# One block of w_in ahead of the layer's barrier, evictions with the norm's factor, and x's last slices stored singly

### What is the reference?

```
xn   = x * rsqrt(mean(x * x) + EPS) * norm_mix          # per token, times a gain per feature
proj = xn @ w_in                                        # split into u, q, k, v, qi, ki, wi, gl
...                                                     # S5 state space, sparse attention, gates
x = x + merged @ w_out
x = x + (silu(gate) * up) @ w_ffn_down                  # gate, up = rmsnorm(x, norm_ffn) @ w_ffn_up
```

### Which lines change?

One block, block 2 (units 4 and 5), is multiplied ahead of the barrier that opens its layer, from xg, by a new function that both the preamble and the end of layer 0 call. In the preamble TensorE waits for the single slices of xg (two new semaphores count them). After the barrier come blocks 1, 3 and 4, all from xg; blocks 1 to 4 are all evicted by VectorE with the norm's factor, as blocks 1 and 2 were before. SP asks for the units in the order 4, 5, 2, 3, 6, 7; in the preamble unit 4 is asked for between x's second and third part. VectorE makes xn and its low parts in turn instead of all xn first. ScalarE makes the high halves of units 10 and 11 ahead of its first exponential, VectorE their low halves ahead of the formulas, followed by the eviction of block 4. In the last layer, x's slices 12 to 15 are stored one by one.

```diff
+        def first_block(pe, layer, gained):
+            for u in (4, 5):
+                pe.wait_ge(u_in[u], 16 * (G_END // 6 * layer + 1))
+                for k in range(8):
+                    kk = 8 * (u - 4) + k
+                    gained(kk)
+                    nc.tensor.matmul(main[2][:, 0:T], ring[:, u, k * P:(k + 1) * P], xg[:, kk, :], start=kk == 0, stop=kk == NT - 1)
...
+                load_x(0)
+                load_x(1)
+                load(4)
+                load_x(2)
+                load_x(3)
                 sp.dma_start(consts[:, 0:4 * P], d["consts"][:, 0:4 * P]).then_inc(consts_in, 16)
+                for u in (5, 2, 3):
+                    load(u)
                 sp.dma_start(consts[:, 4 * P:NCONST], d["consts"][:, 4 * P:NCONST]).then_inc(consts_rest, 16)
+                for u in (6, 7):
+                    load(u)
...
+                first_block(pe, 0, gained)
...
-                                for u in range(2, 8):
+                                for u in (4, 5, 2, 3, 6, 7):
                                     prefetch(u)
-                            store_x(3)
+                            if layer < DEPTH - 1:
+                                store_x(3)
+                                continue
+                            for k in range(12, NT):
+                                sp.wait_ge(resid, 2 * NT + k + 1)
+                                sp.dma_start(o["x"][:, k, :], x[:, k, :]).then_inc(x_out, 16)
                             continue
...
                         if k0 + n == 8:
-                            m.then_inc(units, 1)
+                            m.then_inc(units, 3 if u == 3 else 1)
...
-                        unit_part(2 * f + c, f, c, xg if f < 3 else xn, xh, xl, 0, 8, c == 0, c == 1, made)
+                        unit_part(2 * f + c, f, c, xg if f < 5 else xn, xh, xl, 0, 8, c == 0, c == 1, made)
...
                     mm(side[3][:, 0:T], ones, sum_sq, start=True, stop=True).then_inc(sq_used, 1)
-                    w_in_blocks(1, 2)
-                    for c in range(2):
-                        w_in_unit(3, c, x_made)
-                    w_in_blocks(4, 1)
+                    w_in_blocks(1, 1)
+                    w_in_blocks(3, 2)
                     for c in range(2):
                         w_in_unit(5, c, x_split)
...
+                    if layer < DEPTH - 1:
+                        pe.wait_ge(bank_free[2], (SEQ_UP + 4 * HF + 2 * NT) // 4 + 1)
+                        first_block(pe, layer + 1, lambda k: pe.wait_ge(x_gained, k + 1))
...
                         af(xh[:, k, :], xn[:, k, :], ACT.Copy).then_inc(xh_ready, 1)
+                    highs_to(11)
                     act.wait_ge(params_in, 80)
...
-                    for f in range(3, 10):
+                    for f in range(5, 10):
                         evac_one(f)
...
-                    for k in range(NT):
-                        tt(xn[:, k, :], xg[:, k, :], rs[:, 0, :], ALU.mult).then_inc(xn_ready, 1)
-                    for k in range(NT):
-                        split_low(k)
-                    for f in range(1, 3):
+                    def gather_block(f):
                         dve.wait_ge(units, 2 * f + 2)
-                        tt(proj[:, f, :], main[f][:, 0:T], rs[:, 0, :], ALU.mult).then_inc(bank_free[f], 1)
+                        tt(proj[:, f, :], main[f % 4][:, 0:T], rs[:, 0, :], ALU.mult).then_inc(bank_free[f % 4], 1)
+                    for k in range(NT + 2):
+                        if k < NT:
+                            tt(xn[:, k, :], xg[:, k, :], rs[:, 0, :], ALU.mult).then_inc(xn_ready, 1)
+                        if k >= 2:
+                            split_low(k - 2)
+                    for f in range(1, 4):
+                        gather_block(f)
...
-                    lows_to(8)
+                    lows_to(11)
+                    gather_block(4)
                     dve.wait_ge(trig_ready, 4)
```

More of the change, by code:

```diff
@@ L414, in build @@
         qroped = sem("qroped")
+        x_gained, x_gained_act = sem("x_gained"), sem("x_gained_by_act")
         vt_ready, v_copied, kvn_ready, kvn_copied = sem("vt_ready"), sem("v_copied"), sem("kvn_ready"), sem("kvn_copied")
@@ L444, in _, with load_x, load, gained @@
             def _(sp):
-                for p in range(4):
+                def load_x(p):
                     sp.dma_start(x[:, 4 * p:4 * p + 4, :], d["x"][:, 4 * p:4 * p + 4, :]).then_inc(x_part[p], 16)
+                def load(u):
+                    sp.dma_start(ring[:, u % 6, :], d["w_in"][0, u - 2]).then_inc(u_in[u % 6], 16)
+                load_x(0)
[3 more added lines that the diff above has]
+                load_x(3)
                 sp.dma_start(consts[:, 0:4 * P], d["consts"][:, 0:4 * P]).then_inc(consts_in, 16)
-                for u in range(2, 4):
-                    sp.dma_start(ring[:, u, :], d["w_in"][0, u - 2]).then_inc(u_in[u], 16)
+                for u in (5, 2, 3):
+                    load(u)
                 sp.dma_start(consts[:, 4 * P:NCONST], d["consts"][:, 4 * P:NCONST]).then_inc(consts_rest, 16)
-                for u in range(4, 8):
-                    sp.dma_start(ring[:, u % 6, :], d["w_in"][0, u - 2]).then_inc(u_in[u % 6], 16)
+                for u in (6, 7):
+                    load(u)
+            @block.tensor
+            def _(pe):
+                def gained(k):
+                    if 8 <= k < 12:
+                        pe.wait_ge(x_gained_act, k - 7)
+                    else:
+                        pe.wait_ge(x_gained, k + 1 if k < 8 else k - 3)
+                first_block(pe, 0, gained)
             @block.scalar
@@ L463, in _ @@
                         for k in range(4 + 2 * p, 6 + 2 * p):
-                            nc.scalar.activation(xg[:, k, :], x[:, k, :], ACT.Copy, scale=gn[:, 0, k:k + 1])
+                            nc.scalar.activation(xg[:, k, :], x[:, k, :], ACT.Copy, scale=gn[:, 0, k:k + 1]).then_inc(x_gained_act, 1)
                 act.wait_ge(sq_ready, 4)
@@ L484, in _ @@
                     for k in range(4 * p, 4 * p + 4):
-                        tsc(xg[:, k, :], x[:, k, :], gn[:, 0, k:k + 1], None, ALU.mult)
+                        tsc(xg[:, k, :], x[:, k, :], gn[:, 0, k:k + 1], None, ALU.mult).then_inc(x_gained, 1)
                     if p == 1:
@@ L597, in _ @@
                     if layer == DEPTH - 1:
-                        sp.wait_ge(x_out, 64 * DEPTH)
+                        sp.wait_ge(x_out, 64 * DEPTH + 48)
                     sp.wait_ge(stored, 48)
@@ L645, in w_in_piece @@
                         unit_part(2 * f + c, f, c, xn, xh, xl, k0 % 8, n, c == 0, c == 1)
-                    def x_made(k):
-                        pe.wait_ge(xn_ready, k + 1)
                     def x_split(k):
@@ L1095, in _ @@
                     af(disc[:, 5, :], disc[:, 6, :], ACT.Sin).then_inc(trig_ready, 1)
-                    for f in range(3, 10):
+                    for f in range(5, 10):
                         evac_one(f)
                     act.drain()
-                    act.wait_ge(bank_free[1], 4)
-                    act.wait_ge(bank_free[2], 3)
+                    for bank in range(4):
+                        act.wait_ge(bank_free[bank], 4 if bank < 2 else 3)
                     act.sem_inc(proj_copied, 10)
```

### What does the profiler show before the change?

How to read it: one execution, slowest core, us unless ns; L and a number is a source line. 1 busy time by engine, 2 the same in 40 slices (tenths; PEclk the granted TensorE clock), 3 DMA queues, 4 the chain that set the end, 5 groups by cost and what they waited for, 6 DMA issues and landing times. The chain is left out here.

```text
span 3039.8 us, 58606 instructions
## 1 busy us (share of the span) xinstructions
PE 2994.0 (98%) x23480; PEld 2852.2 (94%) x23480; DVE 1965.2 (65%) x3141; ACT 1247.8 (41%) x1767; POOL 253.3 (8%) x239
## 2 busy tenths in 40 slices
PE   8999999999999999999999999999999999999999
PEld 7988888999999999999988888889999999999999
DVE  7559888577655545555575697885776565455653
ACT  4443333544554333334344422344445443333332
POOL 4320000400000000000043200013000000000000
PEclk9999999999999999999999999999999999999999
DMA  7547444745655655556555473447556555555564
GB/s 253 164 145 203 145 141 145 243 167 178 196 185 182 199 172 174 185 181 206 187 194 167 149 204 126 143 163 230 170 177 199 182 183 198 167 181 181 185 205 135
DMA packets 150191, 546.45 MB, mean 180 GB/s; under 512 B 19824, under 2 KB 25072, under 8 KB 149520
## 3 DMA queue, kind: packets, MB, share of 16 engines
q1 hardware_dynamic: 137296, 507.40, 50.0%
q0 software_dynamic: 12096, 35.67, 4.6%
q10 hardware_dynamic: 640, 1.16, 0.1%
HBM read 536.95 MB, written 7.21 MB: 179 GB/s over the span
## 5 line engine op out<-in xcount | busy, mean ns | idle before, releaser
L1790 DVE TENSOR_TENSOR w_ffn_low<-ring_ffn,w_ffn_high 128x1024 fp32r<-128x1024 f32 (+1 forms) x480 | 638.8, 1332 | 456.0 <-ACT w_ffn_high L1300 456.0
L1300 ACT ACTIVATE w_ffn_high<-ring_ffn 128x1024 fp32r<-128x1024 f32 (+1 forms) x480 | 547.9, 1142 | 641.8 <-PE main L1013 640.9
L1011 PE MATMUL main<-x_ffn_high,w_ffn_high 128*128 128x264 f32 x2816 | 792.1, 281 | 0.0
L1013 PE MATMUL main<-x_ffn_high,w_ffn_low 128*128 128x264 f32 x2816 | 791.7, 281 | 0.0
L1012 PE MATMUL main<-x_ffn_low,w_ffn_high 128*128 128x264 f32 x2816 | 791.7, 281 | 0.0
L1011 PEld LDWEIGHTS main<-x_ffn_high,w_ffn_high 128*128 128x128 f32 x2816 | 526.8, 187 | 0.1
L1012 PEld LDWEIGHTS main<-x_ffn_low,w_ffn_high 128*128 128x128 f32 x2816 | 526.8, 187 | 0.1
L1013 PEld LDWEIGHTS main<-x_ffn_high,w_ffn_low 128*128 128x128 f32 x2816 | 526.8, 187 | 0.0
L1013 PE MATMUL main<-hidden_high,w_ffn_low 128*128 128x264 f32 x1408 | 395.8, 281 | 0.0
L1011 PE MATMUL main<-hidden_high,w_ffn_high 128*128 128x264 f32 x1408 | 395.8, 281 | 0.0
L1012 PE MATMUL main<-hidden_low,w_ffn_high 128*128 128x264 f32 x1408 | 395.8, 281 | 0.0
(11 more groups left out here) (373 smaller groups left out, 4767.7 us busy)
## 6 DMA issues: line engine op xcount, KB each, us to landing
ring_ffn<-in_w_up SPq DMA_DIRECT2D x352, 512.0 KB, 3.2
ring<-in_w_in SPq DMA_DIRECT2D x260, 512.0 KB, 3.4
ring_ffn<-in_w_down SPq DMA_DIRECT2D x128, 704.0 KB, 4.1
ring<-in_w_br SPq DMA_DIRECT2D x64, 512.0 KB, 3.9
ring<-in_w_out SPq DMA_DIRECT2D x64, 512.0 KB, 3.1
w_low<-in_w_in POOLq DMA_DIRECT2D x20, 512.0 KB, 6.9
ring<-in_w_glu SPq DMA_DIRECT2D x16, 512.0 KB, 3.7
out_x<-x SPq DMA_DIRECT2D x8, 528.0 KB, 5.9
```

The source lines that it names most:

```text
L1011: mm(out, wfh[:, slot, w], high[:, kk, :], start=kk == 0, stop=False)
L1013: m = mm(out, wfl[:, slot, w], high[:, kk, :], start=False, stop=kk == chunks * kts - 1)
L1300: af(wfh[:, s, 0:cols], ring_ffn[:, s, 0:cols], ACT.Copy).then_inc(high_ready, 1)
L1790: tt(wfl[:, s, 0:cols], ring_ffn[:, s, 0:cols], wfh[:, s, 0:cols].bitcast(F32), ALU.subtract).then_inc(low_ready, 1)
```

### How fast was the old version?

| | us |
|---|---|
| median of 3 runs | 3043.86 |
| range of the runs | 3041.05 to 3045.55 |
| profiled execution | 3041.63 |
| its span, first to last instruction | 3039.8 |
| TensorE busy | 2994.0 (98%) |
| VectorE busy | 1965.2 (65%) |
| ScalarE busy | 1247.8 (41%) |
| GpSimd busy | 253.3 (8%) |

### What was expected?

TensorE, busy 98% of the span, was taken as the bound, with VectorE's chain the next limit. Layer 0 3.2 + 0.2, layer 1 5.3 + 0.2, end -0.8 gave +8.1 on 3041.63: 3049.7 us; range 3045 to 3058.

### Faster or slower?

The edit hardly moved the run time (+0.34%).

The changed kernel takes 3053.14 us in the median of 13 runs (3049.67 to 3060.26), the kernel before 3042.1 beside it (13 runs, 3041.0 to 3045.93). The ratio is 1.0034 with a 95% interval of 1.0027 to 1.0041: slower by some 10 us, where +8.1 was forecast. The profiled execution took 3054.39 (span 3052.6), 12.8 more than that of before.

What follows compares the result with a forecast made beforehand.

Steps and rivals of the forecast that it cites:

- The barrier: Head of each layer: TensorE arrives last after the ahead block, so L655 starts 4.2 us later in layer 0, 5.3 in layer 1.
- VectorE's chain: After the barrier: TensorE stands 7.6 us for unit 12's low half; block 7 starts 3.2 us later in layer 0, 5.3 in layer 1.
- a cover that is lost: Each layer's head: formulas start after block 4, not beside blocks 3 and 4; one 5.83 us block beside 12.2 us of them.
- the eviction that waits for block 4: VectorE, each head: block 4's eviction waits for that block's end (40.6 us in layer 0), with formulas and later low halves behind it.
- The clock: Block 6, after the stall: lower TensorE clock costs 0 to 0.4 us a layer, taken as 0.2.
- The forecast wait ahead of block 7: TensorE, ahead of block 7: idle of about 1 us for unit 14's low half.
- The last slices: Kernel's end: storing x's last slices singly gains 0.4 to 1.0 us, taken as 0.8.
- The sum: Whole kernel: 3.2 + 0.2 + 5.3 + 0.2 - 0.8 = +8.1 us.
- the chain hides: Rival, both heads: low halves come in time and TensorE keeps what it saves, 10.1 us faster, 3033.8; chance 8%.
- The first barrier is cheap: Rival, layer 0's head: L655 starts at 16.2 and the clock loses nothing, +4.9 us, 3048.8; chance 22%.
- the half-clock rival: Rival, ahead block: half clock throughout, L655 at 23.3 in layer 0, 1.0 more in layer 1; +13.4 us, 3057.3; chance 12%.

Runs made afterwards that it cites:

- the first experiment: Changed kernel with ScalarE's first exponential ahead of units 10 and 11's high halves, block 4's eviction behind the formulas, low halves paired among products and powers: 3033.58 us, ratio 0.9968.

### Why was the prediction right?

*The barrier.* Forecast: L655 4.2 and 5.3 later. Measured: 2.9 and 5.28 (1535.32 - 1525.53 less the 4.5 that layer 1 began with). Layer 1 is exact, and TensorE coming last does cost the 1.55 that VectorE's lead cost, 1.53 and 1.57. In layer 0 the ahead block took 8.85, 1.6 beyond its 7.28 in layer 1, where 2.8 were taken. Both kernels meet this start at a granted 1.00; it stays a loss that only durations show.

*VectorE's chain.* From L686 to the end of unit 12's low half 35.0 were forecast for both layers; measured 52.58 - 17.73 = 34.85 and 1570.95 - 1535.32 = 35.63, so block 6 starts 0.7 and, net of the 4.5, 4.8 later than before (forecast 1.9 and 4.0). The stall is 7.17 and 7.67 for 7.6. Adding to the chain lengthens the stall one to one, breaking it up removes it: this step is shown, by two experiments in opposite directions.

The prediction's picture of a cover that is lost needs one correction: from the sum of squares on, the chain is about as long as before. In layer 0 it took 50.03 - 14.81 = 35.22 before and 34.85 after, in layer 1 34.02 (the row below, of before) and 35.63.

```profile
1558.37 2.40 DVE L1355 TENSOR_TENSOR w_low<-ring,w_in_high 128x1024 fp32r<-128x1024 f32 x2
```

What changed is TensorE's work beside it: from L655 to the end of block 5 it was 37.27 and 36.26, and from L686 it is 27.87 and 28.15. The chain used to fit under that work with 2.0 and 2.2 to spare.

*What starts the chain.* The prediction put it down to the eviction that waits for block 4. That link is wrong as a sole cause. In after the formulas wait for nothing but the work ahead of them on VectorE, the angles behind ScalarE's late exponential (2.34 in layer 0, 3.31 in layer 1) and two low halves; block 4 ends at about the same moment, 39.4. Each of the two gates was taken away alone, and each time block 6 came no more than 0.7 us earlier; with both gone, in the first experiment, the first formula came 2.8 earlier. The prediction's numbers had shown the tie (41.4 against 40.6), its words chose one side.

*The clock.* This term was mis-sized: 0.2 a layer, 1.2 and 1.4 measured. The prediction took the loss behind an idle of 3.41 (1.3 to 1.6) for one of 7.6, and let unit 14's low half hide most of it. Block 6 took 2.3 and 2.5 more, and ends behind that half (ready at 59.73, block 7 at 60.90). The forecast wait ahead of block 7 so does not show in after; it is there when the clock is held up. The Trainium skill ("TensorE: Matmul & The Clock Gate", section "Why this matters for your kernels") warns of idle gaps between bursts of matmuls; the runs agree, with 0.50 after 7.2 and 7.7 of idle and 1.00 where the gap was filled.

*The last slices.* Forecast -0.8, measured -0.9. The four stores of 132 KB in after land in 1.8 in the median, instead of the 2.7 in the earlier trace rows (queue, count, KB, median us to landing):

```profile
out_x<-x SPq DMA_DIRECT2D x4, 132.0 KB, 1.8
```

*The sum.* The heads and the end give 3.0 + 7.4 - 0.9 = +9.5 for 8.1: -0.4 in layer 0, +1.9 in layer 1, of which the clock is the larger part. That layer 0 comes out so near is luck in part: L686 came 1.3 earlier than forecast, and the clock cost 1.0 more. The interval of the runs' +10.3 (8.2 to 12.5) holds the 9.5, and the 8.1 lies just below it. Of the rivals, "the chain hides" is the first experiment, at -9.7 where -10.1 was worked out; it needed another order, with 7.3 from the first formula to unit 12's low half instead of 12.2, and with formulas that no longer stand behind block 4. "The first barrier is cheap" had L655 at 16.2, the forecast at 19.0 and the half-clock rival at 23.3; 17.73 lies between the first two, and in the other six kernels with the ahead block it was 17.91 to 19.59.

### What carries over to other kernels?

Where one engine is busy 98% of the span, time saved on it is real only if the next chain can be shortened by as much: trace from the shared starting point, here the barrier, to the last result that the engine needs, and compare the two lengths. With the same early block the kernel ended 4.6 slower or 9.7 faster by the place of a few operations on VectorE and ScalarE; deliver results in the order of their deadlines, interleaved with the long work that has none. Here a stall of 7.2 and 7.7 us cost more than its length, since the block behind it ran mostly at the lower clock and took 2.3 and 2.5 us longer.

### What did the runs show of the hardware?

The granted clock also fell to 0.50 while TensorE was busy without a gap. In layer 0 of after it did so at the end of this group of twelve matmuls of 12 rows; the 128x128 matmuls behind it then ran at 0.50 (2.00 of 2.00 us busy at 386 to 388):

```profile
382.84 2.93 PE L862 MATMUL side<-rs,consts 12*128 12x264 f32 x12
```

It did not do so behind the same group at 376.87, nor in layer 0 of before. Over the ten traces the stretch takes 11.94 where the clock stays at 1.00 and 13.45 to 16.53 where it falls. That these falls are why equal runs of one kernel spread by 5 to 10 us is my reading; no experiment was made on it. The ahead block at the kernel's start took 8.85 to 10.41 us in the seven kernels that have it, for 7.28 in layer 1; why it varies is open.
